# A hybrid decoder layer on eight cores: recurrence and second-norm steps queued one gate/up block later, and attention banks opened by the first product's flag

**Profile.** How to read it: one execution, slowest core, us unless ns; L and a number is a source line. 1 busy time by engine, 2 the same in 40 slices (tenths; PEclk the granted TensorE clock), 3 DMA queues, 4 the chain that set the end, 5 groups by cost and what they waited for, 6 DMA issues and landing times.

```text
span 2000.2 us, 28025 instructions; the slowest of 8 cores (1983.3 to 2000.2 us)
## 1 busy us (share of the span) xinstructions
PE 1584.9 (79%) x8281; PEld 749.9 (37%) x8430; DVE 1352.0 (68%) x2553; ACT 763.8 (38%) x1270; POOL 140.3 (7%) x121
## 2 busy tenths in 40 slices
PE   0542431666899998899899889988998999897895
PEld 0110111344344454444344434443453444443442
DVE  0688686466577488848865885688488748865544
ACT  0476564244254235315431642244135315431310
POOL 2121112000001000100010010001000200010000
PEclk9876665675899999999999999999999999998898
DMA  9799878025424423451544254335414551542353
GB/s 183 105 120 122 110 98 163 9 84 164 126 89 163 128 49 125 170 156 37 169 148 106 69 188 133 69 99 190 136 46 141 175 130 45 186 129 76 106 163 111
DMA packets 96939, 240.80 MB, mean 120 GB/s; under 512 B 16436, under 2 KB 34740, under 8 KB 96056
## 3 DMA queue, kind: packets, MB, share of 16 engines
q1 hardware_dynamic: 69160, 197.34, 30.9%
q0 software_dynamic: 27632, 41.67, 16.3%
HBM read 263.26 MB, written 36.71 MB: 150 GB/s over the span
## 4 chain that ended last, share of the span: by engine, by line
PE 50%; DVE 24%; issue 14%; DMA 5%; ACT 5%; DVEq 1%; another core or an unknown queue 0%; POOL 0%; ACTq 0%; SPq 0%; POOLq 0%
PE ps L585 15%; PE ps L564 9%; PE ps L571 8%; DVE lt L950 5%; PE ps L603 5%; PE ps L333 4%; DMA w_in_sb<-w_in 2%; DVE lt L996 2%; DVE bnst L1122 2%; DVE hs_sb L950 2%; PE ps L373 2%; DMA xh<-xpreT 2%; DVE hidT L950 2%; DVE xh L950 2%; PE ps L502 2%
## 5 line engine op out<-in xcount | busy, mean ns | idle before, releaser
L564 PE MATMUL ps<-h1T,wgu 128*128 128x512 bf16 (+1 forms) x1544 | 356.0, 374 | 30.2 <-DVE hs_sb L950 21.6
L571 PE MATMUL ps<-h1T,wgu 128*128 128x512 bf16 (+1 forms) x1553 | 348.4, 366 | 1.6
L585 PE MATMUL ps<-wdn,hidT 128*128 128x512 bf16 (+1 forms) x1415 | 326.6, 383 | 12.3 <-DMA wdn<-wdn_b 5.6
L564 PEld LDWEIGHTS ps<-h1T,wgu 128*128 128x128 bf16 x1584 | 146.0, 104 | 204.0 <-issue 72.4
L571 PEld LDWEIGHTS ps<-h1T,wgu 128*128 128x128 bf16 x1584 | 150.0, 102 | 173.7 <-issue 13.4
L585 PEld LDWEIGHTS ps<-wdn,hidT 128*128 128x128 bf16 (+1 forms) x1452 | 137.7, 99 | 174.5 <-issue 25.1
L821 ACT ACTIVATE hs_sb<-ps 128x512 f32<-128x512 f32 (+1 forms) x198 | 108.6, 550 | 189.7 <-PE ps L564 179.2
L950 DVE SCALAR_TENSOR_TENSOR xh<-xh,st,vrow_sb 128x1024 f32<-128x1024 f32 (+1 forms) x132 | 168.7, 1283 | 7.9 <-DVE st L1151 0.9
L950 DVE SCALAR_TENSOR_TENSOR hs_sb<-hs_sb,ps 128x512 f32<-128x512 f32 (+1 forms) x198 | 124.8, 630 | 71.1 <-ACT hs_sb L821 71.0
L333 PE MATMUL ps<-xh,w_in_sb 128*128 128x512 bf16 x250 | 81.3, 486 | 109.7 <-DMA w_in_sb<-w_in 60.2
L950 DVE SCALAR_TENSOR_TENSOR xh<-xh,ps 128x512 f32<-128x512 f32 (+1 forms) x66 | 41.0, 681 | 171.9 <-PE ps L585 171.5
(11 more groups left out here) (189 smaller groups left out, 2081.0 us busy)
## 6 DMA issues: line engine op xcount, KB each, us to landing
wgu<-wgu_b SPq DMA_DIRECT2D x198, 512.0 KB, 3.6
wdn<-wdn_b SPq DMA_DIRECT2D x198, 256.0 KB, 2.9
xh<-xmain SPq DMA_DIRECT2D x32, 512.0 KB, 5.3
yp<-xh SPq DMA_DIRECT2D x32, 512.0 KB, 5.8
wgu_b<-w_gu POOLq DMA_DIRECT2D x6, 1536.0 KB, 31.4
xh<-xpreT POOLq DMA_DIRECT2D x8, 1024.0 KB, 26.3
hidT<-xmainT POOLq DMA_DIRECT2D x8, 1024.0 KB, 11.7
wdn_b<-w_dn POOLq DMA_DIRECT2D x6, 768.0 KB, 36.8
```

What stands on the lines that cost most here:

```text
L564: m = pe.matmul(bG[:, 0:ncol], wgu[:, sl, 0, k, :], h1T[:, k, 0:ncol], start=k == 0, stop=k == 7)
L571: m = pe.matmul(bU[:, 0:ncol], wgu[:, sl, 1, k, :], h1T[:, k, 0:ncol], start=k == 0, stop=k == 7)
L585: m = pe.matmul(ps[s][0:nt, :], hidT[:, f, s * nt:(s + 1) * nt], wdn[:, i % 4, f2, :], start=f == 0, stop=f == NF - 1)
```

**Old kernel.**

| what | value |
|---|---|
| time, median of 3 (lowest to highest) | 2007.34 us (2006.13 to 2011.71) |
| profiled execution: its time, its span | 2001.82 us, 2000.2 us |
| PE busy | 1584.9 us (79%) |
| DVE busy | 1352.0 us (68%) |
| ACT busy | 763.8 us (38%) |
| POOL busy | 140.3 us (7%) |
| chain that ended last | PE 50%, DVE 24%, issue 14%, DMA 5%, ACT 5% |
| granted clock of the cores, mean | 0.898 to 0.904 |

**Task.**

```python
xr, gate, q, k, v = split(x @ w_in + b_in)
xc = causal_conv(xr)                               # width 4
r, i = sigmoid(xc @ w_a + b_a), sigmoid(xc @ w_x + b_x)
a = exp(-8 * r * softplus(-lam)); u = sqrt(1 - a*a) * (i * xc)
h_t = a_t * h_{t-1} + u_t                          # a scan over time
y_lru = gelu(gate) * h
y_attn = sink_softmax(rope(q) @ rope(k).T, window 128) @ v
y = concat(rms_norm(y_lru), rms_norm(y_attn)) @ w_out + b_out
h1 = layer_norm(ALPHA * x + y)
ffn = (silu(h1 @ w_gate) * (h1 @ w_up)) @ w_down
h2 = layer_norm(ALPHA * h1 + ffn)
```

**Patch.** The tables that say at which block a step is queued are altered, most entries of the recurrence by one block, and attention begins at block 18 and ends in block 26 (the fifth visited in the down part, at down step 8) in place of 17 and 25. In `att_pv` the product with zeros that opened each bank of the attention sums is left out; the first product of the bank carries the `start` flag in its place.

```diff
-ATT_AT = 17
+ATT_AT = 18
 ATT_END = ATT_AT + 9
 CONV = (0, 1, 8, 9)
 CAST = (1, 2, 9, 10)
-GATE = (2, 3, 10, 11)
-NEG = (3, 4, 11, 12)
-ROOT = (5, 13)
-SCAN = (6, 7, 14, 15)
-MIXL = (7, 8, 15, 16)
-SQS = (8, 9, 16, 17)
-LN2_STAT = (2, 2, 3, 4)
-LN2_ROOT = 5
-LN2_MUL = (5, 5, 11, 12)
-LN2_ADD = (10, 10, 13, 13)
+GATE = (3, 4, 11, 12)
+NEG = (4, 5, 12, 13)
+ROOT = (6, 14)
+SCAN = (7, 8, 15, 16)
+MIXL = (8, 9, 16, 17)
+SQS = (10, 11, 17, 18)
+LN2_STAT = (2, 2, 3, 3)
+LN2_ROOT = 6
+LN2_MUL = (6, 6, 11, 11)
+LN2_ADD = (10, 10, 13, 14)
...
-                pe.matmul(ob[:, 0:260], zero_b[:, 0:128], zero_b[:, 0:260], start=True, stop=False)
             pe.wait_ge(*a_v[n, it, "MSK"])
             for g in range(4):
                 m = pe.matmul(ob[:, g * 65:(g + 1) * 65], pT[:, it % 4, g * 128:(g + 1) * 128], vaug[:, s + ib, j, :],
-                              start=False, stop=ib == 1 and g == 3)
+                              start=ib == 0 and g == 0, stop=ib == 1 and g == 3)
```

**Predicted.** DVE, working without a gap, was taken to bound gate/up blocks 0 to 16. Gains of about 2 and 0.9 us against a 3.4 us stall gave net +0.5 us a tile, some 4 us slower: 2011 us, range 1990 to 2028.

**Outcome.** The edit cost 0.99% of the run time.

The changed kernel is slower: the ratio of its time to that of the kernel before is 1.0099 (95% interval 1.007 to 1.0129), about 20 us on 2007. Three executions took 2022.54, 2028.43 and 2030.26 us, where the kernel before took 2003.98 to 2011.71 us; executions in which one die had a lower clock (2124 and 2188 us here, three in the first experiment) are left out everywhere. The profiled execution took 2022.54 us, its span was 2021.1 us.

The account below looks back on a forecast made before the run.

Parts of the forecast that it names:

- Gate/up waits move and do not vanish: Gate/up blocks 0 to 16: most of PE's waiting on DVE moves to the gate/up pass; about 2 us won a tile.
- The rival: Gate/up: waits for sums and casts vanish, 5 us a tile instead of 2, near 1988 us; chance 0.28 (faster by over 0.3%).
- Zero products, 0.9 us a tile: Attention sums: leaving out eight zero products of 260 columns, about 0.11 us each, wins 0.9 us a tile.
- The stall, 3.4 us a tile: Down part, step 11: PE stalls for the evicted banks behind DVE's norms, losing about 3.4 us a tile.
- The net of +0.5 us a tile: Whole main tile: gate/up and zero-product gains against the down loss leave +0.5 us a tile over seven or eight full tiles.
- Later square roots, perhaps 0.5 us a tile: Later square roots cost perhaps 0.5 us more, added beside the net of the tiles.

Follow-up runs that it names:

- the first experiment: The kernel before with only the zero products left out and the start flag on each bank's first product; ratio 0.998 to the kernel before, about 4 us faster.

**Why the prediction was right in its direction and too small in its size.**

The prediction gave 2011 us, about 4 us slower, with a range of 1990 to 2028 us, and gave "slower by over 0.3%" the highest of its three chances, 0.42. The kernel became 0.99% slower, some 20 us: about 2027 us by the ratio, just inside the upper end of the range, and two of the three executions (2028.43 and 2030.26 us) lie beyond it.

The main cause of the outcome is a new stall of PE in the down part. At step 11 of the 22 down steps the second half of the down product begins, in the banks that held the first half, so PE must have the evicted banks there. Attention ends one block later than before, that is two down steps later, and DVE's attention norms stand between its end and the eviction. With the eviction put ahead of the norms and PE's four attention transposes three steps later, all else as changed, the kernel took 1991.95 us, 0.9926 of the time before, and the down part of a main tile 42.2 us in place of 46.3. With attention moved and the tables left as they were, the time was 1.0118 of that before.

- **Gate/up waits move and do not vanish: right.** The prediction held that DVE's rate sets the gate/up blocks 0 to 16, so that the altered tables would win only what one more block of spreading gives, about 2 us a tile. PE's waits for DVE and ACT in gate/up were 63.8 us before and 61.2 after (core 2, 600 to 1980 us). In main tile 5 of that core, block 18's gate product starts 82.7 us after the gate/up part began, where it was 85.5; 1.1 us of the 2.8 is attention work that only moved, so 1.7 us was won. With only the tables between two runs, gate/up took 102.0 and 100.4 us a tile. The rival, that these waits were a matter of order and 5 us a tile would vanish, fell with that.

- **Zero products, 0.9 us a tile: right.** Left out alone they gave 0.5 us in gate/up and 0.3 in down, and 0.2% of the kernel.

- **The stall, 3.4 us a tile: right in mechanism, mis-sized.** Taking it away gave 4.1 us a tile. The waits were nearly as reckoned: 0.35 us for the transposes, then 2.20 us for the bank, in nearly every tile. What the sum left out is the clock behind the wait. The eight products of step 11 took 2.9 us on average (56 tiles of the eight cores, 2.0 to 3.4), where they took 1.9 before the change and eight undisturbed ones take 1.7. Where the clock stayed full they took 2.2, paced by the four evictions, which come 0.6 us apart; the rest, 0.7 us, is the clock. The lower clock could last beyond step 11: in the six main tiles 2 to 7 it was granted for 3.1 us of each down part on average, and for none of it before the change or with the eviction first. The granted clock of three stretches of main tile 5 on core 2, with the wait at 1426.7 to 1428.9 us (us, busy times, clock, share and rate of DMA):

```profile
1421.00:1426.30 5.30, 5.01 (x23) 2.06 (x21) 2.92 (x11) 1.91 (x4) 0.00 (x0) 1.00 0.48 133
1428.90:1432.30 3.40, 3.36 (x8) 1.12 (x9) 1.69 (x3) 0.00 (x0) 0.00 (x0) 0.50 0.00 0
1432.30:1436.40 4.10, 4.05 (x28) 2.21 (x28) 0.00 (x0) 1.17 (x2) 0.00 (x0) 1.00 0.36 107
```

- **The net of +0.5 us a tile, times "seven or eight full tiles": the step that failed.** Main tiles 2 to 7 came to +1.4 us each. The other two places were taken for tiles like these and are not. In the first main tile the tables won nothing: DVE has only the sample block's second norm to do there, and gate/up went from 96.3 to 97.6 us, where with attention moved and the old tables it took 94.2. With the new tables PE stood idle there for 7.1 us in place of 5.2, and the lower clock lasted 7.7 us in place of 3.8; why the tables do this was not looked into. The down part of this tile grew by 4.3 us, and the eviction put first took 3.5 of them back. In the sample block, the feed-forward of the sample rows ahead of the main tiles, a down step has two products and not eight, so three steps hide little of the norms; its down part went from 28.3 to 32.8 us, and to 28.0 with the eviction first. These two places are 10 of the 20 us. A steady tile was multiplied where the first two had to be priced by themselves.

- **Later square roots, perhaps 0.5 us a tile: not seen.** In main tile 5 of core 2 DVE waits 0.53 us for ACT ahead of block 14's first pass, but the last product of the recurrence still ends 75.4 us after the first convolution step began, against 73.7 before. That is little more than the two passes (1.5 us) of the block that now comes before it.

**What to carry to other kernels.**

A step moved one slot later in a woven schedule does not move one slot for everybody: where the slots get shorter (from a gate/up block to two down steps, and to two products in a small tile) look up what stands behind it in the same engine's order, and who needs that. Here over 7 us of attention's last steps and its norms, nearly all on DVE, stood in front of an eviction that PE needed five down steps (8.8 us) after attention ended, and two of the five steps were given away. To put the urgent small work (the eviction) ahead of the patient chain (the norms) gave 35 us, where the whole change had lost 20. Price the first and the small tiles of a loop apart from the steady ones.

**What the runs showed of the hardware.**

**Behind a wait of PE of about 2 us the granted clock often fell.** In the changed kernel it fell below 1.00 in the eight products behind the wait for the evicted banks (2.2 to 2.6 us, with 0.3 to 0.7 us of waiting shortly before) in 47 of 56 tiles. On core 2, from 1428.9 us on, it was 0.50 for all eight; behind the same wait of 2.20 us in a tile of core 0 it stayed at 1.00, and the eight took 2.2 us:

```profile
688.86 2.39 PE L584 MATMUL ps<-wdn,hidT 128*128 128x512 bf16 x8 [2.20 <-DVE xh L949]
...
688.90:691.10 2.20, 2.18 (x9) 0.55 (x10) 1.60 (x3) 0.00 (x0) 0.00 (x0) 1.00 0.00 0
```

In the kernel before, a fall is seen in gate/up: PE waited 3.66 us until 1377.9 for sums of squares, and in the stretch from there the clock was 0.72 on average:

```profile
1377.91 1.02 PE L359 MATMUL ps<-ones_f,lt 128*128 128x2 f32 x8 [3.66 <-ACT lt L740]
...
1377.90:1384.00 6.10, 5.86 (x23) 2.76 (x24) 5.58 (x6) 1.67 (x4) 1.72 (x1) 0.72 0.09 35
1384.00:1390.00 6.00, 6.00 (x32) 3.01 (x32) 3.44 (x7) 2.25 (x5) 0.82 (x1) 1.00 0.49 178
```

The Trainium skill's page "TensorE: Matmul & The Clock Gate", in Part 1, says that the gate of PE's clock knows two levels only, 1.2 and 2.4 GHz. The traces agree: every granted clock recorded in these five profiled executions is 0.50 or 1.00, and a value between them, like 0.72, is the mean of a stretch that holds some of each.

**DVE operations stood still while POOL added the residual.** In the changed kernel, POOL's adds and DVE's product and `u` pass, from the two engines' timelines of core 2:

```profile
1373.03 3.30 POOL L1373 TENSOR_TENSOR xh<-xh,vrow_sb 128x1024 f32<-128x1024 f32 x1 [113.83 <-DMA xh<-xmain]
1377.86 2.35 POOL L1373 TENSOR_TENSOR xh<-xh,vrow_sb 128x1024 f32<-128x1024 f32 x1 [1.53 <-DMA xh<-xmain]
...
1374.39 2.48 DVE L1002 TENSOR_TENSOR lt<-pg_sb,lt 128x512 f32<-128x512 f32 x1
1378.25 2.50 DVE L949 SCALAR_TENSOR_TENSOR lt<-lt 128x512 f32<-128x512 f32 x1
1382.49 0.69 DVE L1002 TENSOR_TENSOR lt<-pg_sb,lt 128x512 f32<-128x512 f32 x1
```

The DVE product takes 0.69 us alone and 2.48 us beside POOL, and both long ones end about 0.55 us after POOL's add: they seem to have started only then. That is some 3.6 us in this tile, in the very stretch where DVE sets the pace; in the same tile of the kernel before the two took 2.74 and 2.36 us. In the gate/up parts of the changed kernel, on all eight cores, none of the 383 operations of these two kinds without an add of POOL beside them took over 0.70 us. The Trainium skill's "GPSIMD Engine Reference", section 1, lists POOL's interfaces to SBUF as shared with DVE, with contention for DVE instructions that have two SBUF inputs; both of these have two, and the trace agrees. What it would give to move POOL's adds elsewhere was not tried.
